# Eight weight slots copied to bf16 from memory to memory, and the slot loads of the first merge issued after the branch sums

### What is the reference?

```python
h = rmsnorm(x)
qa,ka,va,qb,kb,vb,qm,gates = split(h @ w_in)          # gates: sigmoid(. + b_gate), 3 x 1024
oa = band_attention(qa,ka,va)                         # own chunk of 64 and 8 before, relative bias
ob = differential_attention(qb,kb,vb)                 # two softmax maps, ALiBi, chunk-causal
om = cross_attention(qm, memory)                      # 256 memory tokens
x = x + (gates[0]*(oa@w_oa) + gates[1]*(ob@w_ob) + gates[2]*(om@w_om)) @ w_out
a,g = split(rmsnorm(x) @ w_up)                        # 2 x 2816
x = x + (gelu(causal_dwconv3(a)) * g) @ w_down
y = rmsnorm_final(x)
```

### What does the change do?

The eight late slots are also loaded as f32 in step 0 and not stored from the ring, as before. Each of them is now written to `wscr` once by a DMA from `wslots` (f32) to `wscr` (bf16), both in DRAM, issued by GpSimd: three during the attention of step 0, five during that of step 1. In step 1 all slots but those of step 0's down-projection come from `wscr` as bf16, through SyncE, and none of the eight is stored any more. In the merge of step 0 GpSimd issues the load for slot `mg` f + 3 behind the two sums of f instead of ahead of them.

```diff
     kept_late = [key for key in SLOT_KEYS if key in [("mg", 4), ("mg", 6), ("out", 0)] or key[0] == "up" and key[1] % 2]
-    keep_load = {key: load_no[(1 if key in kept_late else ("mem", 0) if key[0] == "mem" else 0, key)] for key in SLOT_KEYS}
-    kept_loads = {w: key for key, w in keep_load.items()}
+    keep_load = {key: load_no[(("mem", 0) if key[0] == "mem" else 0, key)] for key in SLOT_KEYS}
+    kept_loads = {w: key for key, w in keep_load.items() if key not in kept_late}
     from_f32 = lambda w: w <= keep_load[loads[w][1]]
...
+    def p_keep_late(key):
+
+        c, x = slot_cols(key), kept_late.index(key)
+        pool.e.dma_start(out=wscr[slot_no[key], :, 0:c], in_=wslots[slot_no[key], :, 0:c]).then_inc(*v.up_dma("keptl%d" % x, ("kept", key)))
...
     def p_attn(n):
         its = items(n)
+        late_keys = {(0, 0): 0, (0, 8): 1, (0, 20): 2, (1, 0): 3, (1, 12): 4, (1, 24): 5, (1, 36): 6, (1, 48): 7}
         for i, (kind, h, kt, j, q0, q1, u, first, last) in enumerate(its):
+            if (n, i) in late_keys:
+                p_keep_late(kept_late[late_keys[n, i]])
...
         for f in range(8):
             g = [wk[:, (f % 2) * 3 + bb, 0:c] for bb in range(3)]
-            if n < 2:
-                p_cast(*loads[load_no[(n, ("mg", f))] + NRING])
...
             pool.e.tensor_tensor(out=U[:, f, 0:c], in0=g[0], in1=g[2], op=ALU.add).then_inc(*v.up("p_m", ("m", n, f)))
-        if n < 2:
+            if n == 0:
+                p_cast(*loads[load_no[(n, ("mg", f))] + NRING])
+        if n == 0:
             for x in range(2):
                 p_cast(n, ("up", x + 1))
```

### Where does the old version spend its time?

The page is one execution under the profiler, slowest core; times in us unless marked ns, Lnnn a source line. Parts: engine busy times, 40 slices in busy tenths (PEclk is TensorE's granted clock), DMA queues, the critical chain, the costliest instruction groups (busy, mean ns, idle before and its releaser), DMA issues.

```text
span 3129.9 us, 52595 instructions; the slowest of 8 cores (3095.8 to 3129.9 us)
## 1 busy us (share of the span) xinstructions
PE 2745.2 (88%) x17260; PEld 1387.9 (44%) x17260; DVE 1497.1 (48%) x2904; ACT 1254.2 (40%) x2246; POOL 507.6 (16%) x913
## 2 busy tenths in 40 slices
PE   3678799978999999999989999999999999996666
PEld 1233344434444544444434444454445454444554
DVE  1252455537354644547363745483547445462334
ACT  1232335423453346533333345234533365322732
POOL 1003110121002100121012100310031001321710
PEclk8779899999999999999999999999999999998878
DMA  9557784577415542255425432544154423688986
GB/s 242 126 139 152 189 226 114 137 213 212 162 50 185 168 172 79 87 187 178 149 87 189 176 135 84 204 156 148 63 189 162 141 81 106 192 205 236 143 179 217
DMA packets 133986, 489.48 MB, mean 156 GB/s; under 512 B 51308, under 2 KB 61852, under 8 KB 92060
## 3 DMA queue, kind: packets, MB, share of 16 engines
q1 hardware_dynamic: 54016, 357.79, 33.5%
q0 software_dynamic: 63712, 91.01, 17.7%
q10 hardware_dynamic: 15996, 37.32, 3.2%
HBM read 473.17 MB, written 83.45 MB: 178 GB/s over the span
## 4 chain that ended last, share of the span: by engine, by line
PE 70%; DMA 13%; DVE 8%; issue 5%; ACT 3%; POOL 1%; DVEq 0%; ACTq 0%; SPq 0%; POOLq 0%
PE ps L456 20%; PE ps L1457 18%; PE ps L464 8%; PE ps L817 7%; PE ps L902 4%; DMA s_ring<-wslots 4%; PE ps L881 3%; PE ps L819 2%; DMA s_ring<-wscr 2%; DMA s_kbT<-cbk 2%; DMA s_wk<-xp 2%; PE ps L1515 2%; PE ps L821 2%; DVE s_wk L1017 1%; PE ps L314 1%
## 5 line engine op out<-in xcount | busy, mean ns | idle before, releaser
L1457 PE MATMUL ps<-s_Q,s_ring 128*128 128x512 bf16 (+2 forms) x3552 | 658.3, 347 | 60.5 <-DVE s_Q L414 28.5
L456 PE MATMUL ps<-s_hT,s_ring 128*128 128x512 bf16 (+1 forms) x2816 | 581.7, 366 | 41.3 <-DMA s_ring<-wscr 20.5
L1457 PEld LDWEIGHTS ps<-s_Q,s_ring 128*128 128x128 bf16 x3552 | 338.1, 100 | 361.9 <-issue 78.2
L456 PEld LDWEIGHTS ps<-s_hT,s_ring 128*128 128x128 bf16 x2816 | 267.4, 100 | 341.2 <-issue 59.9
L957 ACT ACTIVATE s_pT<-ps,s_biasB 128x1024 bf16<-128x1024 f32 (+1 forms) x320 | 278.7, 903 | 164.9 <-PE ps L881 164.0
L1399 DVE TENSOR_TENSOR s_wk<-ps,s_wk 128x512 f32<-128x512 f32 (+1 forms) x216 | 138.8, 647 | 348.3 <-PE ps L456 332.5
L817 PE MATMUL ps<-s_ring,s_U 128*128 128x512 bf16 x1136 | 278.3, 387 | 26.0 <-DVE s_xt L836 17.6
L1386 ACT ACTIVATE s_wk<-ps,s_bg 128x512 f32<-128x512 f32 (+1 forms) x216 | 139.0, 652 | 343.2 <-PE ps L456 340.9
L950 ACT ACTIVATE s_pT<-ps 128x1024 bf16<-128x1024 f32 (+3 forms) x256 | 180.7, 743 | 187.3 <-PE ps L881 169.9
L1542 ACT ACTIVATE s_abuf<-ps 128x512 f32<-128x512 f32 (+1 forms) x198 | 110.8, 560 | 331.2 <-PE ps L1457 330.7
L902 PE MATMUL ps<-s_vb,s_pT 128*128 128x129 bf16 x2176 | 190.1, 225 | 12.6 <-DVE s_wk L1017 6.6
(11 more groups left out here) (167 smaller groups left out, 3212.0 us busy)
## 6 DMA issues: line engine op xcount, KB each, us to landing
s_ring<-wscr SPq DMA_DIRECT2D x186, 1024.0 KB, 5.8
s_ring<-wscr SPq DMA_DIRECT2D x62, 1152.0 KB, 6.2
s_ring<-wslots POOLq DMA_DIRECT2D x32, 1024.0 KB, 12.3
s_wk<-xp SPq DMA_DIRECT2D x56, 512.0 KB, 7.7
wscr<-s_ring SPq DMA_DIRECT2D x26, 1024.0 KB, 6.6
s_xt<-xp POOLq DMA_DIRECT2D x32, 512.0 KB, 5.2
y_p<-s_xt ACTq DMA_DIRECT2D x32, 512.0 KB, 4.5
s_ring<-wscr SPq DMA_DIRECT2D x16, 768.0 KB, 4.3
```

The lines of the kernel that those rows point to most:

```text
L456: m = pe.e.matmul(bk[:, 0:ncols], lhsT=wv[0:kpart, k, c0:c0 + 128], rhs=rhs(k), start=(k == 0), stop=(k == K - 1))
L1457: m = pe.e.matmul(bank(key)[:, c0:c1], lhsT=wv[:, k, (cc % 2) * 128:(cc % 2 + 1) * 128], rhs=hF[:, k, c0:c1], start=(k == 0), stop=(k == K ...
```

### How long did it take before?

| what | before |
|---|---|
| median of 3 runs | 3128.45 us (3122.39 to 3132.38) |
| profiled execution, its own time | 3130.91 us |
| its span (slowest core, core 1) | 3129.9 us; cores 3095.8 to 3129.9 |
| TensorE busy | 2745.2 us (88%) |
| VectorE / ScalarE / GpSimd busy | 48% / 40% / 16% |
| `s_ring<-wslots` (f32 to bf16), 1024 KB, x32 | 12.3 us from issue to landing |
| `s_ring<-wscr` (bf16), 1024 KB, x186 | 5.8 us from issue to landing |
| `wscr<-s_ring` (bf16 store), 1024 KB, x26 | 6.6 us from issue to landing |
| GpSimd's DMA queue, share of 16 engines | 17.7% |
| chain that ended last | PE 70%, DMA 13%, DVE 8%; of it `s_ring<-wslots` 4% |

### What did the forecast say?

The prediction took TensorE (88% busy) to bound the kernel, except where f32 weight loads in steps 0 and 1 outlast three ring slots. It summed 3128.45 - 28.2 (step 1) + 4 (copies) + 0 (step 0's order) to 3104 us, range 3094 to 3119.

### Faster or slower?

New time over old: 0.9947, so faster.

The changed kernel takes 3110.57 us (median of 6, 3103.62 to 3117.03) against 3126.87 us for the kernel before (median of 4, 3122.39 to 3132.38). The ratio is 0.9947 (95% interval 0.9923 to 0.9971), so the gain is 0.53%, 16.6 us, and lies between 9.1 and 24.1 us. In some executions one die of the chip, or both, shows a lower clock and takes some per cent longer; those are left out of every ratio, median and range.

What follows compares the result with a forecast made beforehand.

Steps and rivals of the forecast that it cites:

- step 1 becoming what step 2 is: Step 1's merge and up-projection: without eight f32 loads and their stores, its DMA list becomes that of step 2.
- 28.2 for step 1: Merge and up-projection: ceiling of the gain, 189.2 us in step 1 less 161.0 us for the same work in step 2.
- 4 for the copies: Attentions of steps 0 and 1: eight copies, each taken to land in 9.4 us, mostly hidden; 4 us charged.
- TensorE gives the gain of step 1 on to the end whole: From step 1 to the kernel's end: TensorE sets the end and passes on the gain, at most 28.2 us.
- about two slots of head start: Step 1's attention: a slot lasts about 13 us, a load has about two slots of time, so most is hidden.
- The forecast's other side: Step 1's attention: five copies each hold back a needed load, 47 us against 28.2 gained, 3147 us; chance of slower 0.03.
- The order of loads and sums in step 0: Step 0's merge: loads issued behind the two additions instead of ahead; charged 0 us net, give or take 3.
- The reason given: Step 0's merge: loads go some 2.6 us later, but last additions no longer stand behind a load waiting 9.65 us.

### Why was the prediction right, and what its size missed?

**The main cause.** The change is faster because step 1's merge and up-projection no longer carry f32 loads and stores at once. In the mean of the cores that stretch, from the first branch product of the merge to the last up-projection matmul, fell from 181.2 to 157.4 us; everything ahead of it took 596.1 and 596.5 us, everything behind it 2338.2 and 2336.1. With the eight slots loaded as bf16 but still stored it took 159.1 us, with eight f32 loads and no stores 161.7, with both 181.2. So the two cost 1.7 and 4.3 us singly and 23.8 together. With the f32 loads, SyncE's wait for their landing and stores of unrelated data, which no ring slot waits for, it took 178.9 us, against 162.8 without those stores: it is the traffic of the stores beside the f32 loads, not the slots that they hold. On core 1 these stores raised the landing of an f32 load from 8.8 to 12.8 us and that of a bf16 load from 5.3 to 7.9, where TensorE uses up a slot of the merge in 7.8 us (600.01 to 607.78) and the ring has three slots. SyncE's wait for an f32 landing, which stood ahead of its next load, adds to this: with store and wait one load later the stretch took 171.4 us, with the store alone behind that load 178.9, so 7.5 us go to the wait; without stores the same wait cost 1.1 us.

The Trainium skill, DMA: Bandwidth & Descriptors, section "Issuing engines are not separate DMA queues", says that DMAs issued by the scalar, sync or gpsimd engine end up on the same 16 DMA engines and interleave. These runs agree: an f32 load issued by GpSimd landed in 8.8 us without SyncE's stores and in 12.8 us beside them.

**The direction and the place: right.** The prediction took the gain from step 1 becoming what step 2 is, and it did: on the slowest core the merge and up-projection took 162.7 us against the 161.0 of step 2 before.

**The size: two terms missed by 4 us each and cancel, a third was left out.** The forecast was a gain of 24 us (3128 to 3104), 28.2 for step 1 (189.2 less the 161.0 of step 2) less 4 for the copies. The measured gain is 16.6 us (9.1 to 24.1). The 28.2 us were read from one core, the slowest, which was among those that had lost most in this stretch: it took 184.2 us there, the mean of the cores is 181.2, the quickest core had 174.3, and in step 2 the mean was 157.2. The term was therefore about 24 us, and 23.8 came. The copies cost nothing instead of 4 us. With both put right the sum still gives 24 us, so it is luck that these two errors don't show, and neither explains the 16.6.

The step that did not hold, as far as these runs show, is the last one, that TensorE gives the gain of step 1 on to the end whole. On one chip the mean of the cores' spans was 3111.0 us in 18 executions of the kernel before. It was 3092.8 us (6 executions) with the copies and the old order, 3094.7 (5) without the copies and 3095.4 (7) with stores beside bf16 loads. That is 18.2, 16.3 and 15.6 us less, where step 1 of the profiled executions was 24.0, 23.8 and 22.1 us shorter: 6 to 8 us less than step 1 gave, each time. On the slowest core the medians fell from 3128.13 to 3110.08, 3109.67 and 3109.18 us, by 18 to 19.

**The copies: charged 4 us, cost none.** The prediction took a copy for 9.4 us to landing and left 4 us for held-back loads. A copy landed in 16.4 us in step 1's attention and pushed cast loads from 9.4 to 13.2 us, and still TensorE waited for no DMA there on any core, and it was busy for 139.8 us of 152 in both kernels. Without any copy, the same loads coming from slots stored earlier, the kernel took 3109.67 us (median, ratio 0.9937), and with the copies, on the same chip and with the old order, 3110.08 (0.9937). The price of a copy was put at little more than half of what it was; that about two slots of head start, some 26 us by the prediction's 13 us for a slot, would hide most of it fits all this. The forecast's other side, five copies that each hold up a load that TensorE needs (3147 us), did not come: this attention took 164.5 us with the copies and 164.6 before.

**The order of loads and sums in step 0: charged 0, worth 0.** Alone it gave a ratio of 1.0009 (0.9983 to 1.0035). The reason given, that later loads and earlier sums cancel, was incomplete. The last sums did start earlier, 61.4 us after the first branch product of this merge instead of 68.1 on core 1. But the weights of the output projection were not there either, and its matmuls began after 70.2 us instead of 69.7.

**What stays open.** Where the 6 to 8 us went. The long rest of the program took 2330.6 to 2344.7 us in the mean of the cores in kernels whose code is the same there, more than the difference sought. In the pair of profiled executions of the two main kernels nothing seems lost: the mean of the cores fell by 25.5 us, of which step 1 explains 23.8. But that pair overstates the change: by their own times the one of the kernel before (3130.91 us) was 4.0 us above the median of its kernel, the one of the changed kernel (3107.07 us) 3.5 below. Step 1 was read in one execution of each kernel, with f32 loads and stores together in two (181.2 and 181.8 us). And why two kinds of traffic that cost 1.7 and 4.3 us singly cost 23.8 together is shown only as far as the landing times above.

### What carries over to other kernels?

Where a prefetch ring feeds TensorE, count everything that shares the DMA engines in that stage, on all queues, and not only the loads: two kinds of traffic that almost hide, at 1.7 and 4.3 us, cost 24 us together here, on a ring of three slots. Traffic that has no early deadline, like a one-time conversion, belongs in a stage whose loads have head start to spare, where it may even land slowly. Five copies moved from a stage with a DMA share of 0.73 to one of 0.52; three went to an attention where they doubled the share from 0.45 to 0.90 and landed in up to 29.1 us (median of two), and that stage took no longer. Read a stage on all cores before its difference goes into a sum, look for what stands right behind a wait before counting on its removal, and don't count a stage's gain as the program's before the timed runs say so.

### What did the runs show of the hardware?

A f32 to bf16 copy from DRAM to DRAM of 1 MB (as bf16) landed in 16.4 us (median of five on core 6; 13.5 to 16.9 over the cores), while a cast load into SBUF of the same size beside it landed in 13.2 (10.4 to 13.7), and without the copies in 8.5 to 9.4.

Exchanging a store and a load that SyncE issued 0.4 us apart moved the delay from one to the other: the 1152 KB bf16 loads of core 1 went from 10.8 to 7.6 us (median of three), the stores of that size from 6.2 to 18.2 (median of two), and step 1 from 181.2 to 178.9 us.

Short waits of TensorE can cost more than their length. Its granted clock was 0.95 in step 1 with the waits and 0.99 without, a mix of the levels 1.2 and 2.4 GHz, and 6.3 of the 26.5 us gained there on the slowest core are the same matmuls run at the higher level for more of the time. There is no fixed price for a wait in these traces: behind one of 4.01 us 24 gate matmuls took 7.03 us instead of 5.34, and behind one of 2.50 us the same 24 convolution matmuls took 2.78 us in one kernel and 4.45 in the other.
